# A conformer convolution layer on eight cores: fewer split weight chunks, more taps and totals on ScalarE and GpSimd

## The chip, the cores and the metric

The kernel runs on the 8 cores of one Trainium2 chip (dies of cores 0 to 3 and 4 to 7), each on its own 256 tokens; nothing is exchanged. The metric is the device time of the slowest core in microseconds, as a median of runs. The median before is 282.02 us (281.99 to 282.29, 3 runs).

## What is computed

One layer with the convolution mixer, then a final RMSNorm. Width 1024, inner width 2048, 2048 tokens, everything float32.

```
hn = rmsnorm(x, norm_g)
a, b, gate = split(hn @ w_in, 3)          # w_in: 1024 x 6144
v = a * sigmoid(b)
v = causal_dwconv(v, w_dw) + b_dw         # 31 taps for each of 2048 channels
v = layernorm(v, ln_g, ln_b)              # over the 2048 channels
x = x + (silu(v) * silu(gate)) @ w_out    # w_out: 2048 x 1024
out = rmsnorm(x, final_g)
```

## The kernel before, in words

Channels lie on partitions, tokens along the free side. The inner width is 16 blocks of 128 channels, taken as 8 pairs. A core holds its 256 tokens and 30 before them (286 columns in all for A and B, which the convolution needs; 256 for the gate).

**Chunks.** The input product is 48 chunks, each one block of A, B or gate: 8 matmuls over the 1024 rows, into one of 4 PSUM banks (`u`). `ORDER` is G0, then for each pair B, A, B, A, and one gate chunk after each pair from pair 1 on (the first pair has none); the remaining eight gates stand last. So pair p from 1 on takes five chunks: 5 to 9, 10 to 14, ..., 35 to 39, and chunks 40 to 47 are gates. Each engine has its own program, written out by a loop over these chunk numbers ("steps"); semaphores tie them together.

**Two kinds of product.** A chunk in `FULL` multiplies float32 weights as they came (L816). Any other chunk is split (L824): ScalarE rounds the weights to a high half `w_hi` (L416), the low half `w_lo` is made, and TensorE does three reduced-precision products, hi*hi, hi*lo and lo*hi. `w_lo` is made in one of two ways: VectorE subtracts (`make_lo`, L549), or ScalarE writes the negated high half (L419) and GpSimd issues a DMA that adds the weights from memory to it (`add_lo`, L742). Before, 12 chunks are full and 36 split, 20 of these with VectorE's low half and 16 with the DMA's. The halves are made `LOOK` steps ahead. Weights land in `RAW` buffers, the halves in `SPLIT` slots. The 16 rows of w_out are always split by VectorE.

**The convolution.** ScalarE drains B (sigmoid, L431) and the gates (L435); VectorE multiplies A with it into `v` (L558). Of the 31 taps of a block, ScalarE computes the first `ACT_TAPS` as products, two beside each other in a buffer of 512 columns (L460, L463), and GpSimd adds these up (`add_products`, L754, and the two halves at last, L758); there are `PROD` = 4 buffers, so ScalarE waits for GpSimd where it is four fills ahead. VectorE does the other taps as multiply-adds into PSUM (`conv_tap`, L599) and merges both sums (L570). How many products and conv steps stand in each step is set by a planner, `paced`, which gives each step a budget (`ACT_STEP`, `DVE_STEP`) and subtracts fixed and unit costs; it also gives the steps of the squares (L469) and of the sums.

**LayerNorm.** A shift taken from the first two pairs is subtracted from the first three (L576) and folded into the first tap of the others. For each pair TensorE multiplies the centered block and its square with a matrix of 1/2048 (`add_sums`, L842, L846), 4 matmuls of 256 columns, each of which shows as two records; the last pair's come right after its merge. The last three input chunks (`LATE`) are run after these sums, and rstd is spread over the partitions in the midst of them (L794). Then VectorE and ScalarE normalise, apply silu and gate and split y, while TensorE does the output product (L873, 192 matmuls of 512 columns), and the tail adds x and normalises the rows.

## Time and profile before

| | |
|---|---|
| median of 3 runs | 282.02 us |
| profiled execution, its own time | 283.27 us |
| span of the slowest core (core 0) | 281.5 us |
| busy share of the span: TensorE, VectorE, ScalarE, GpSimd | 85%, 81%, 67%, 49% |
| chain that ended last, by engine: VectorE, TensorE | 53%, 25% |
| moved by DMA | 46.34 MB, mean 165 GB/s |

PE is TensorE, PEld its weight loads, DVE VectorE, ACT ScalarE, POOL GpSimd, SP SyncE. PEclk is the clock granted to TensorE as a share of full speed. The chain is followed back from the last instruction to what released each step. Float32 matmuls show as two records each. Timeline rows start with the start and the length in us; a row with "x10" is ten instructions in a run. A row of busy time reads: stretch, its length, then for PE, PEld, DVE, ACT and POOL the busy us and the instructions, then PEclk, the busy share of the DMA engines, GB/s.

### The profile page before, as it was taken

To read this page: it belongs to the slowest core of one execution; us is meant where nothing else is said; L and a number is where in the kernel's file an instruction comes from. 1 tells how busy PE (TensorE), PEld (TensorE's weight loads), DVE (VectorE), ACT (ScalarE), POOL (GpSimd) and SP (SyncE) were. 2 spreads that over 40 slices of the span, in tenths; PEclk is the share of its full clock that TensorE was granted. 3 is DMA by queue.
4 is the path that set the end of the run, shared out by engine and by line. 5 is a ranking of instruction groups with operands and counts; after the bars stand their busy time and mean duration, and the time that the engine had idled before them with its cause. 6 is when DMAs were issued, how large, how long until landed. Compare 5 with 4: busy or idle time off the path is not lost.

```text
span 281.5 us, 3981 instructions; the slowest of 8 cores (270.1 to 281.5 us)
## 1 busy us (share of the span) xinstructions
PE 239.8 (85%) x1336; PEld 216.8 (77%) x1336; DVE 228.2 (81%) x449; ACT 188.0 (67%) x349; POOL 137.5 (49%) x128
## 2 busy tenths in 40 slices
PE   0379949999989699999998989995169899999991
PEld 0367949999989599989998978883058788888880
DVE  0459374899999999999999999999977399984043
ACT  3137874799999969899999969841036468662121
POOL 2400213398998987977999999980001000000000
PEclk9999986999999799999999999886658888888887
DMA  6972999659978989688407912422002299900011
GB/s 150 291 244 64 281 285 295 194 134 240 278 169 232 249 241 232 158 223 190 110 2 181 343 55 88 123 110 75 0 3 75 75 316 331 365 35 0 0 75 75
DMA packets 13556, 46.34 MB, mean 165 GB/s; under 512 B 1632, under 2 KB 1888, under 8 KB 13536
## 3 DMA queue, kind: packets, MB, share of 16 engines
q1 hardware_dynamic: 11232, 37.71, 40.5%
q0 software_dynamic: 2304, 8.39, 16.6%
q8 instruction: 10, 0.16, 0.2%
q14 instruction: 10, 0.08, 0.1%
HBM read 45.04 MB, written 1.05 MB: 164 GB/s over the span
## 4 chain that ended last, share of the span: by engine, by line
DVE 53%; PE 25%; DMA 8%; issue 6%; ACT 5%; SPq 2%; DVEq 0%; POOLq 0%; POOL 0%; ACTq 0%
DVE acc L599 35%; PE u L873 16%; DVE w_lo L549 10%; PE u L816 5%; DMA w_raw<-w_in_dram 4%; DMA w_lo<-w_in_dram 4%; PE u L824 3%; ACT w_hi L416 2%; DVE conv L570 2%; DVE v L558 2%; DVE acc L596 1%; DVE h L632 1%; PE bc_ps L842 1%; ACT w_lo L419 1%; DVE conv L576 1%
## 5 line engine op out<-in xcount | busy, mean ns | idle before, releaser
L599 DVE SCALAR_TENSOR_TENSOR acc<-v,wdw,acc 128x256 f32<-128x256 f32 x288 | 115.6, 476 | 0.0
L754 POOL TENSOR_TENSOR pacc<-pacc,prod 128x512 f32<-128x512 f32 x80 | 108.3, 1429 | 10.1 <-ACT prod L463 9.8
L824 PE MATMUL u<-h_hi,w_hi 128*128 128x286 f32 (+1 forms) x288 | 87.1, 303 | 5.4 <-DMA w_lo<-w_in_dram 5.4
L824 PE MATMUL u<-h_lo,w_hi 128*128 128x286 f32 (+1 forms) x288 | 85.4, 297 | 0.0
L824 PE MATMUL u<-h_hi,w_lo 128*128 128x286 f32 (+1 forms) x288 | 85.2, 296 | 0.0
L463 ACT ACTIVATE prod<-v,wdw 128x256 f32<-128x256 f32 x160 | 69.3, 509 | 4.9 <-POOL pacc L754 4.6
L549 DVE TENSOR_TENSOR w_lo<-w_raw,w_hi 128x1024 fp32r<-128x1024 f32 x36 | 59.1, 1653 | 14.9 <-ACT w_hi L416 14.9
L416 ACT ACTIVATE w_hi<-w_raw 128x1024 fp32r<-128x1024 f32 x52 | 54.5, 1056 | 10.1 <-DMA w_raw<-w_in_dram 8.5
L824 PEld LDWEIGHTS u<-h_hi,w_hi 128*128 128x128 f32 x288 | 55.5, 193 | 6.3 <-issue 6.0
L824 PEld LDWEIGHTS u<-h_lo,w_hi 128*128 128x128 f32 x288 | 55.5, 193 | 0.2
L824 PEld LDWEIGHTS u<-h_hi,w_lo 128*128 128x128 f32 x288 | 55.4, 192 | 0.0
L816 PE MATMUL u<-h,w_raw 128*128 128x256 f32 (+1 forms) x176 | 44.9, 417 | 2.0 <-DVE h L632 1.9
L816 PEld LDWEIGHTS u<-h,w_raw 128*128 128x128 f32 x176 | 36.5, 210 | 9.2 <-issue 2.3
L770 POOL TENSOR_TENSOR stat<-stat 128x1 f32<-128x1 f32 x2 | 1.1, 547 | 63.9 <-DVE stat L715 63.9
L742 POOL DMA_DIRECT2D w_lo<-w_in_dram x16 | 14.4, 901 | 34.5 <-ACT w_lo L419 34.2
L873 PE MATMUL u<-w_hi,y_hi 128*128 128x512 f32 x64 | 27.8, 434 | 0.8 <-ACT gate L435 0.8
L873 PE MATMUL u<-w_lo,y_hi 128*128 128x512 f32 x64 | 27.7, 433 | 0.0
L873 PE MATMUL u<-w_hi,y_lo 128*128 128x512 f32 x64 | 27.7, 433 | 0.0
L842 PE MATMUL bc_ps<-conv,ones_e 128*128 128x256 f32 x32 | 10.6, 463 | 12.1 <-DVE conv L570 11.9
L842 PEld LDWEIGHTS bc_ps<-conv,ones_e 128*128 128x128 f32 x32 | 6.8, 227 | 14.2 <-DVE conv L570 12.9
L873 PEld LDWEIGHTS u<-w_hi,y_hi 128*128 128x128 f32 x64 | 13.9, 218 | 4.0 <-ACT gate L435 1.2
L419 ACT ACTIVATE w_lo<-w_raw 128x1024 fp32r<-128x1024 f32 x16 | 17.0, 1061 | 0.0
(68 smaller groups left out, 212.8 us busy)
## 6 DMA issues: line engine op xcount, KB each, us to landing
w_raw<-w_in_dram SPq DMA_DIRECT2D x48, 512.0 KB, 7.2
w_lo<-w_in_dram POOLq DMA_DIRECT2D x16, 512.0 KB, 7.4
w_raw<-w_out_dram SPq DMA_DIRECT2D x16, 512.0 KB, 6.7
x_sb<-xT_dram SPq DMA_DIRECT2D x4, 288.0 KB, 5.2
rows<-x_rows_dram SPq DMA_DIRECT2D x2, 512.0 KB, 8.8
out_dram<-rows SPq DMA_DIRECT2D x4, 256.0 KB, 2.0
fin_g<-final_g_dram SPq DMA_DIRECT2D x1, 512.0 KB, 7.5
wdw<-w_dw_dram SPq DMA_DIRECT2D x1, 248.0 KB, 9.5
```

The lines of the kernel that those rows point to most:

```text
L416: nc.scalar.activation(part(w_hi, nth_split(i) % SPLIT, D), part(w_raw, i % RAW, D), ACT.Copy)\
L419: nc.scalar.activation(part(w_lo, nth_split(i) % SPLIT, D), part(w_raw, i % RAW, D), ACT.Copy, scale=-1.0).then_inc(neg_set, 1)
L463: nc.scalar.activation(dst, tap(c, k), ACT.Copy, scale=weight(c, k)).then_inc(prod_ready, 1)
L549: nc.vector.tensor_tensor(part(w_lo, slot, D), part(w_raw, i % RAW, D), part(w_hi, slot, D).bitcast(f32), ALU.subtract).then_inc(lo_set, 1)
L558: nc.vector.tensor_tensor(part(v, blk, T)[:, FIRST:T], u[i % UBANKS][:, FIRST:T], part(sig, blk % 2, T)[:, FIRST:T], ALU.mult).then_inc(v_ ...
L599: nc.vector.scalar_tensor_tensor(out=a, in0=tap(c, k), scalar=weight(c, k), in1=a, op0=ALU.mult, op1=ALU.add)\
L742: pool.dma_start(part(w_lo, slot, D), source(i), accum_op=ALU.add).then_inc(lo_added[slot], 16)
L754: nc.gpsimd.tensor_tensor(total, total, part(prod, fill % PROD, 2 * TOK), ALU.add)\
L816: last = nc.tensor.matmul(to, w_raw[:, at:at + P], hk(h if i else xg, k, lo), start=k == 0, stop=k == KD - 1)
L824: last = nc.tensor.matmul(to, stationary(w, i, k), hk(hp, k, lo), start=k == 0 and n == 0, stop=k == KD - 1 and n == 2)
L842: nc.tensor.matmul(mean_bc, ones_e[:, :], part(conv, 2 * p + side, TOK), start=p == 0 and side == 0, stop=p == PAIRS - 1 and side == 1, sk ...
L873: last = nc.tensor.matmul(u[2 * t + b][:, :], y_parts[y][:, t * P:(t + 1) * P], w[:, at:at + BANK], start=k == 0 and n == 0, stop=last_k a ...
```

## The change

Full precision now covers all B and gate chunks: 32 chunks full, 16 (the A chunks) split. Of these, the first two have their low half from VectorE and 14 from the DMA. ScalarE takes 14 taps of each block in pairs 0 to 6 and 12 in pair 7, instead of 12 everywhere; VectorE 17 (19 in pair 7) instead of 19. The products of pair 0 are made and added block by block, not alternately, and block 0's may start once its own v is there. GpSimd keeps running totals of the centered pairs 0 to 5 and of their squares (`add_totals`); TensorE then sums the totals and pairs 6 and 7, in three groups just ahead of the last three chunks, where there were eight groups through the stage. Buffers, look-ahead and the planner's budgets change too.

```diff
-FULL_CHUNKS = (0, 1)
-FULL_GATES = tuple(range(6, 16))
-ACT_TAPS = 12
-DVE_TAPS = TAPS - ACT_TAPS
-ADDS = ACT_TAPS // 2
-ACT_STEP, DVE_STEP = 3.4, 3.4
-LOOK = 4
-RAW, SPLIT, PROD, PACC, SQ, UBANKS = 6, 7, 4, 6, 4, 4
-LO_BY_DMA = tuple(range(6, 3 * BLOCKS, 2))
+ACT_TAPS = (14, 14, 14, 14, 14, 14, 14, 12)
+DVE_TAPS = tuple(TAPS - taps for taps in ACT_TAPS)
+ADDS = tuple(taps // 2 for taps in ACT_TAPS)
+TOTAL_PAIRS = 6
+ACT_STEP, DVE_STEP = 3.7, 3.7
+LOOK = 6
+RAW, SPLIT, PROD, PACC, SQ, UBANKS = 10, 5, 4, 6, 4, 4
+LO_BY_DMA_FROM = 2
...
-FULL = [i < N_IN and (i in FULL_CHUNKS or ORDER[i][0] == PART_G and ORDER[i][1] in FULL_GATES) for i in range(N_ALL)]
+FULL = [i < N_IN and ORDER[i][0] != PART_A for i in range(N_ALL)]
...
 def lo_on_dve(i):
-    return i not in LO_BY_DMA
+    return i >= N_IN or ORDER[i][1] < LO_BY_DMA_FROM
...
+def couples_of(p):
+    if p == 0:
+        return [(j, s) for s in range(2) for j in range(ADDS[p])]
+    return [(j, s) for j in range(ADDS[p]) for s in range(2)]
...
+def act_ready(n):
+    p, _, s = COUPLES[n // 2]
+    return AT[PART_A, 2 * p + (s if p == 0 else 1)] + (1 if p == 0 else 2)
...
-SUM_STEP = [step + 1 for step in SQUARE_STEP]
+TOTAL_STEP = [step + 2 for step in SQUARE_STEP]
...
+            def add_totals(p):
+                if p == 1:
+                    wait_centered(pool, 0)
+                else:
+                    pool.wait_ge(total_c_set, p - 1)
+                wait_centered(pool, p)
+                nc.gpsimd.tensor_tensor(total_c[:, :], part(conv, 0, 2 * TOK) if p == 1 else total_c[:, :],
+                                        part(conv, p, 2 * TOK), ALU.add).then_inc(total_c_set, 1)
+                pool.wait_ge(squared, p + 1)
+                if p > 1:
+                    pool.wait_ge(total_s_set, p - 1)
+                nc.gpsimd.tensor_tensor(total_s[:, :], part(sq, 0, 2 * TOK) if p == 1 else total_s[:, :],
+                                        part(sq, p % SQ, 2 * TOK), ALU.add).then_inc(total_s_set, 1)
...
             for i in range(N_IN - LATE):
                 project(i)
                 if i == SHIFT_STEP:
                     sum_for_shift()
-                for p in range(PAIRS):
-                    if SUM_STEP[p] == i:
-                        add_sums(p)
-            for p in range(PAIRS):
-                if SUM_STEP[p] >= N_IN - LATE:
-                    add_sums(p)
+            pe.wait_ge(total_c_set, TOTAL_PAIRS - 1)
+            add_columns(TOTAL_PAIRS - 1, total_c, total_s)
+            for p in range(TOTAL_PAIRS, PAIRS):
+                wait_centered(pe, p)
+                last = add_columns(p, part(conv, p, 2 * TOK), part(sq, p % SQ, 2 * TOK))
+            last.then_inc(sums_done, 1)
```

`add_columns(p, means, squares)` issues two matmuls over the two halves of `means`, waits for the totals of squares or the pair's square, and issues two more over `squares`. By the planner's numbers the totals of pairs 1 to 5 stand after GpSimd's adds of steps 25, 26, 29, 34 and 39, the products of pair 7 start at step 40, and the merge of pair 7 is planned for step 45 (before: past the last step).

## Rows read from the trace of the kernel before

**Rows 1.** spans of all cores and their mean granted clock: the slowest
```profile
core 0: 281.5 us, clock 0.895
```

**Rows 2.** chain of waits, 204 us to the output product: start, length, what
```profile
205.91 0.42 DVE conv L570
...
224.53 44.39 PE u L873 x168
```

**Rows 3.** chain of waits from 50 to 206.4 us, shares by line
```profile
by line: DVE acc L599 62.1%; DVE w_lo L549 18.4%; issue 4.7%; DVE conv L570 3.4%; DVE v L558 2.8%; DVE acc L596 2.6%; ACT w_hi L416 1.3%; DVE conv L576 1.1%; ACT prod L463 1.0%; DVE acc L593 1.0%; PE u L824 0.7%; ACT w_lo L419 0.6%; PE bc_p
```

**Rows 4.** timeline of TensorE, 20 to 42 and 160 to 178 us
```profile
25.10 0.50 PE L824 MATMUL u<-h_hi,w_hi 128*128 128x286 f32 x1
...
37.76 0.30 PE L824 MATMUL u<-h_hi,w_lo 128*128 128x286 f32 x1
41.88 0.58 PE L824 MATMUL u<-h_hi,w_hi 128*128 128x286 f32 x1 [3.82 <-DMA w_lo<-w_in_dram]
...
162.90 3.62 PE L816 MATMUL u<-h,w_raw 128*128 128x256 f32 x16
...
169.22 9.05 PE L816 MATMUL u<-h,w_raw 128*128 128x256 f32 x40
```

**Rows 5.** the page's 40 slices, TensorE's busy tenths
```profile
PE   0379949999989699999998989995169899999991
```

**Rows 6.** timeline of VectorE to 80 us
```profile
18.80 1.22 DVE L549 TENSOR_TENSOR w_lo<-w_raw,w_hi 128x1024 fp32r<-128x1024 f32 x1 [0.43 <-ACT w_hi L416]
...
55.86 5.98 DVE L549 TENSOR_TENSOR w_lo<-w_raw,w_hi 128x1024 fp32r<-128x1024 f32 x1 [1.03 <-ACT w_hi L416]
...
74.74 3.61 DVE L599 SCALAR_TENSOR_TENSOR acc<-v,wdw,acc 128x256 f32<-128x256 f32 x9
```

**Rows 7.** timeline of GpSimd, 50 to 195 us
```profile
70.23 4.80 POOL L754 TENSOR_TENSOR pacc<-pacc,prod 128x512 f32<-128x512 f32 x3 [0.62 <-ACT prod L463]
74.98 0.83 POOL L742 DMA_DIRECT2D w_lo<-w_in_dram  x1
...
75.58 5.29 POOL L754 TENSOR_TENSOR pacc<-pacc,prod 128x512 f32<-128x512 f32 x4
...
130.19 14.51 POOL L754 TENSOR_TENSOR pacc<-pacc,prod 128x512 f32<-128x512 f32 x10 [1.84 <-ACT prod L463]
...
161.71 12.41 POOL L754 TENSOR_TENSOR pacc<-pacc,prod 128x512 f32<-128x512 f32 x10
174.03 1.47 POOL L758 TENSOR_TENSOR pacc<-pacc 128x256 f32<-128x256 f32 x2
```

**Rows 8.** groups of instructions, forms apart: count, busy, mean ns, idle before
```profile
L549 DVE TENSOR_TENSOR w_lo<-w_raw,w_hi 128x1024 fp32r<-128x1024 f32 x36 | 59.1, 1653 | 14.9 <-ACT w_hi L416 14.9
```

**Rows 9.** timeline of ScalarE to 80 us
```profile
16.06 1.06 ACT L416 ACTIVATE w_hi<-w_raw 128x1024 fp32r<-128x1024 f32 x1 [6.09 <-DMA w_raw<-w_in_dram]
17.71 1.06 ACT L416 ACTIVATE w_hi<-w_raw 128x1024 fp32r<-128x1024 f32 x1 [0.60 <-DMA w_raw<-w_in_dram]
...
75.94 2.52 ACT L463 ACTIVATE prod<-v,wdw 128x256 f32<-128x256 f32 x6
```

**Rows 10.** busy time in two stretches, core 0
```profile
60.00:174.00 114.00, 108.76 (x752) 104.53 (x752) 114.00 (x238) 106.23 (x215) 103.75 (x88) 0.99 0.69 181
180.00:190.00 10.00, 10.00 (x40) 8.48 (x39) 10.00 (x26) 4.96 (x11) 9.15 (x9) 0.81 0.33 106
```

**Rows 11.** split matmuls (L824) alone, TensorE only: core 0, then core 2
```profile
66.00:72.00 6.00, 6.00 (x51) 6.00 (x50) 1.00 0.95 255
...
66.00:72.00 6.00, 6.00 (x45) 6.00 (x44) 0.81 0.92 246
```

**Rows 12.** busy time in a stretch, core 4
```profile
60.00:174.00 114.00, 108.54 (x752) 104.18 (x752) 114.00 (x245) 107.47 (x219) 105.16 (x90) 1.00 0.74 185
```

**Rows 13.** busy time in two stretches, core 2
```profile
60.00:174.00 114.00, 114.00 (x718) 110.48 (x717) 110.77 (x241) 103.07 (x208) 99.75 (x85) 0.81 0.69 180
...
226.00:268.00 42.00, 37.81 (x167) 30.98 (x165) 29.84 (x40) 20.12 (x33) 1.09 (x2) 1.00 0.43 141
```

More of the change, by code:

```diff
@@ L111, with adds_of @@
 TAP, MERGE, CENTER = "tap", "merge", "center"
+def couples_of(p):
+    if p == 0:
+        return [(j, s) for s in range(2) for j in range(ADDS[p])]
+    return [(j, s) for j in range(ADDS[p]) for s in range(2)]
+def adds_of(p):
+    if p == 0:
+        return [(j, s) for s in range(2) for j in range(1, ADDS[p] + 1)]
+    return [(j, s) for j in range(1, ADDS[p] + 1) for s in range(2)]
+COUPLES = [(p, j, s) for p in range(PAIRS) for j, s in couples_of(p)]
+COUPLE_AT = {couple: n for n, couple in enumerate(COUPLES)}
+ADD_ORDER = [(p, j, s) for p in range(PAIRS) for j, s in adds_of(p)]
+ADD_AT = {add: n for n, add in enumerate(ADD_ORDER)}
+FILLS = [(p, j, s) for p, j, s in COUPLES if j]
+FILL_AT = {couple: n for n, couple in enumerate(FILLS)}
 def conv_order():
@@ L119, in conv_order @@
     for p in range(PAIRS):
-        for n in range(2 * DVE_TAPS):
+        for n in range(2 * DVE_TAPS[p]):
             order.append((TAP, p, n // 2, n % 2))
@@ L155, in adds_ready @@
     done = 0
-    while done < 2 * ADDS * PAIRS:
-        p, j, side = done // (2 * ADDS), done % (2 * ADDS) // 2 + 1, done % 2
-        if 2 * ACT_TAPS * p + 4 * min(j, ADDS - 1) + 2 * side + 2 > products:
+    while done < len(ADD_ORDER):
+        p, j, side = ADD_ORDER[done]
+        if 2 * COUPLE_AT[p, min(j, ADDS[p] - 1), side] + 2 > products:
             break
@@ L167, in dve_ready @@
     if what == MERGE:
-        return next((i + 2 for i in range(N_IN) if ACT_UNTIL[i] >= 2 * ACT_TAPS * (p + 1)), N_IN)
+        return next((i + 2 for i in range(N_IN) if ACT_UNTIL[i] >= 2 * COUPLE_AT[p, ADDS[p] - 1, 1] + 2), N_IN)
     return AT[PART_A, 2 * p + 1] + 1
@@ L347, in adds_through @@
         def adds_through(p, j, side):
-            return 2 * ADDS * p + 2 * (j - 1) + side + 1
+            return ADD_AT[p, j, side] + 1
         def taps_through(p, j, side):
-            return 2 * DVE_TAPS * p + 2 * j + side + 1
+            return 2 * sum(DVE_TAPS[:p]) + 2 * j + side + 1
         def wait_centered(eng, p):
@@ L834, in sum_for_shift, with add_columns @@
                 last.then_inc(shift_bc, 1)
-            def add_sums(p):
-                wait_centered(pe, p)
-                if p == 0:
-                    pe.wait_ge(shift_set, 1)
+            def add_columns(p, means, squares):
+                first, last = p == TOTAL_PAIRS - 1, p == PAIRS - 1
                 for side in range(2):
-                    nc.tensor.matmul(mean_bc, ones_e[:, :], part(conv, 2 * p + side, TOK),
-                                     start=p == 0 and side == 0, stop=p == PAIRS - 1 and side == 1, skip_group_check=True)
-                pe.wait_ge(squared, p + 1)
+                    nc.tensor.matmul(mean_bc, ones_e[:, :], part(means, side, TOK), start=first and side == 0,
+                                     stop=last and side == 1, skip_group_check=True)
+                if first:
+                    pe.wait_ge(total_s_set, TOTAL_PAIRS - 1)
+                else:
+                    pe.wait_ge(squared, p + 1)
                 for side in range(2):
-                    last = nc.tensor.matmul(sq_bc, ones_e[:, :], part(sq, 2 * (p % SQ) + side, TOK),
-                                            start=False, stop=p == PAIRS - 1 and side == 1, skip_group_check=True)
-                last.then_inc(square_used, 1)
+                    done = nc.tensor.matmul(sq_bc, ones_e[:, :], part(squares, side, TOK), start=False,
+                                            stop=last and side == 1, skip_group_check=True)
+                return done
             for i in range(N_IN - LATE):
```

46 lines of the change are left out of this document (27 added, 19 removed).

## The prediction

> **What bounds the kernel now.** I read five views in this order: spans of all cores, the chain of waits, the groups of instructions, windows with the granted clock, and the timelines of GpSimd, VectorE, ScalarE and TensorE. The profiled run took 283.27 us with a slowest span of 281.5 us [rows 1], so 1.77 us lie around the span; its median sister runs took 282.02, 1.25 less. I sum against the profiled run and take the same difference off 282.02.
>
> The end of the chain is read first [rows 2]. VectorE merges the last conv block at 205.91 + 0.42 = 206.33. TensorE then makes the pair's LayerNorm sums and runs the last three gate chunks around the spread of rstd, and the output product starts at 224.53. From conv done to output start is 18.2 us; from output start to the end of the span 281.5 - 224.5 = 57.0 us. Before 206.33 the chain is VectorE: 62.1% of 50 to 206 us is L599 taps, 18.4% (29 us) L549, the low halves of the weights [rows 3]. Yet the last A chunk, which feeds the last pair, left TensorE at 162.9, when the next gate chunk began [rows 4]. So 43 us lie between the last input of the convolution and its last output: VectorE lags, and TensorE idles for it (5 and 1 in the 28th and 29th slice of 7 us [rows 5]).
>
> Two side facts matter. L549 takes 1.2 us when GpSimd is quiet (at 18.80) and 5.98 us, at 55.86, beside GpSimd's adds [rows 6]; GpSimd's own adds take 12.41/10 = 1.24 us each end to end where VectorE runs only taps, and 14.51/10 = 1.45 where L549 runs too [rows 7]. The Trainium skill (SBUF — State Buffer, section Who interferes with whom) says a VectorE operation with two SBUF inputs and a GpSimd operation that reads SBUF exclude each other for a whole instruction; by that rule, the trace agrees: L549 has two SBUF inputs, while the taps have one (acc lies in PSUM) and disturb nobody.
>
> **The change, engine by engine.** The input stage has a rotation: B, A, B, A, gate for each pair of blocks, chunks 10 to 14 for pair 2, and so on to chunk 39. I cost one rotation on each engine.
>
> *VectorE.* Leaves: 18 of 20 input L549 (16 of them in the loop) at 1.2 to 6 us; the 59.1 us of the group over 36 [rows 8] less the 18 that stay at 1.22 leave 37 us. Taps go from 304 to 276; 9 taps take 3.53 us ([rows 6], 3.61 with the pipeline's end), 0.39 each: 11 us less. New rotation: 34 x 0.39 + two merges 0.7 + two products for v 0.75 = 14.8 us, plus some 0.5 of short waits: 15.3.
>
> *ScalarE.* Leaves 22 weight passes (52 down to 30 in the input) of 1.05 us; products rise from 192 to 220 at 2.52/6 = 0.42 [rows 9]. New rotation: 28 x 0.42 + 0.2 for the two with bias + two sigmoids and a gate 0.9 + two A chunks x 2 x 0.97 = 3.9 + a square 0.6 = 17.4 us.
>
> *GpSimd.* Adds of 512 columns go from 80 to 94, with 10 more for the totals; DMA issues from 16 to 14, each holding the queue about 0.6 us (74.98 to 75.58 [rows 7]). Rotation: 12 x 1.24 + 1.4 for two short ones (1.47, [rows 7]) + 1.2 = 17.5 us. The totals cost 2 x 1.24 = 2.5 us per pair, 12.4 us in all, and the planner puts all five into steps 25 to 39.
>
> *TensorE.* A full-precision gate chunk is 16 records; 40 records took 9.05 us, 0.222 each with the last one's tail taken off, at a granted clock of 1.00, the 2.4 GHz level: 3.55 us. For a B chunk of 286 columns x 286/256 = 3.97 us. A split chunk: 96 records from 25.10 to 37.76, so 24 x 0.133 = 3.2 us [rows 4]. So B and gate chunks each get 0.7 us dearer (gate 2.85 by 256/286). Rotation at clock 1.00: 2 x 3.97 + 2 x 3.2 + 3.55 = 17.9 us. At a granted 0.81, which lies between the engine's two levels, 40 full-precision records took 10 us (180 to 190 us [rows 10]), 0.25 each, and six split microseconds hold 45 records on core 2 where core 0, at 1.00, has 51 [rows 11]: both 1.13 times longer, so 20.1 us. The LayerNorm sums shrink from 64 records to 24, about 0.25 us each: 6 us, all before the last three chunks.
>
> *Transfers.* A rotation moves 7 pieces of 0.52 MB in 17.9 to 20.1 us, 183 to 205 GB/s; the loop now runs at 181 on average [rows 10] and TensorE waits once for it, below, with room above. The deeper weight buffer (10) and the look-ahead of 6 let the first DMA-made low half start at once, so the stall of 3.82 us at 41.88 [rows 4] goes; if it stayed, add 3.8. Against that, VectorE's early L549 now ends with chunk 4 instead of 3, one load later (the rounding of two loads starts as they land, at 16.06 and 17.71, 1.65 apart [rows 9]), and h is queued behind it on VectorE: +1.7 us.
>
> *What is not in the trace.* An add of totals reads conv and sq instead of prod: same shape, so between 1.24 and 1.6 (4.80/3, [rows 7]); I take 1.24, since no two-input VectorE work is left in the loop. The changed order of the first pair only starts GpSimd earlier; nothing behind it: 0, at most 1 either way. GpSimd's new waits for centered blocks and squares hold back its adds behind them; VectorE's merges wait for those adds. The planner puts 2 to 3 chunks (7 to 12 us) between a merge and its total, so I cost 0 for them, up to 5 if GpSimd lags more than that.
>
> **The clock decides which engine is slowest.** At 1.00 TensorE (17.9), GpSimd (17.5, or 20.0 with totals) and ScalarE (17.4) are nearly equal; at 0.81 TensorE is (20.1). In the trace six cores (core 0 and core 4 stand for them, one of each die) ran at 0.99 to 1.00 from 60 to 174 us with mostly split chunks and were at 0.81 by 180, after the full-precision gate chunks had followed one another since 162.9; two cores of die 0 sat at 0.81 through the whole stretch (core 2) [rows 4, 10, 12, 13]. With two chunks in three in full precision from the start, I expect 0.81 on most cores from about the first rotation. The Trainium skill (TensorE: Matmul & The Clock Gate, section Seeing it yourself) says that a peak-current limiter takes a whole die to 13/16 of the clock once three of its cores run dense matmuls. The trace disagrees for split chunks (1.00 on cores of both dies with all eight dense); by that rule the time would be that of my forecast.
>
> **The sum (forecast).** Split chunks now start at 25.1 + 1.7 = 26.8. Chunks 2 to 9 (four split, three B, one gate) take 12.8 + 11.9 + 3.6 = 28.3: 55.1. Six rotations at 20.1: 175.7; the shift sums 2: 177.7. With the clock falling halfway through the first rotation instead of at its start, 1.1 less: 176.6. GpSimd: rotations of 17.5 fit; its totals leave it about 5 us behind (12.4 less 3 x 2.6), so pair 7 is added by 176.6 + 0.8 + 5 + 13.8 (10 x 1.24 + 1.4) = 196.2, merged by 197. TensorE's next five gate chunks end at 196.6 too: the convolution no longer makes it wait. Sums 6, three gate chunks 12, spread and gate 1.3: output starts at 215.9. The output stage stays at 0.81: + 57.0 = 272.9 of span against 281.5, 8.6 less; 282.02 - 8.6 = 273.4. I say **273**. From the end of the last A chunk to the output start the path shrinks from 61.6 us (224.5 - 162.9) to 43.3 (215.9 - 172.6), 18 less; 10 of these come back ahead of it (172.6 against 162.9), as dearer rotations at the lower clock.
>
> **Rivals.**
> *The clock stays at 1.00 until the gate chunks.* For it: six cores before [rows 10, 12] and single full-precision chunks that did nothing. Six rotations of 17.9: 164.5 with the shift. Now GpSimd is the bound: totals leave it 11 us behind, so pair 7 ends at 164.5 + 0.8 + 11 + 13.8 = 190.1, conv done 190.9, then the old 18.2 and 57.0: span 266, time 266.6. If the output stage also runs at 1.00 (core 2, at 1.00, has 167 records in 37.81 us, 0.226 each; core 0, at 0.81, 168 in 44.39, 0.264 [rows 2, 13]; 192 records in the output) up to 7 less: 259.6.
>
> *GpSimd becomes the bound and gives all back (slower).* One mechanism: its adds stay at the disturbed price. At 1.45 a rotation is 12 x 1.45 + 2.6 = 20.0; from 55.9 six rotations, totals 14.5 and a last pair of 15.9 end at 206.3, merge 207: 0.7 past today's, so the span is 282.2 and the time 282.7. It decides from 1.44 us an add; at 1.6 it would be 296. For it: the rows at 70 and 130 us [rows 7], and GpSimd will now add without pause. Against: an L549 ran beside each of them, which leaves the loop, and the row at 161.71 shows 1.24 with VectorE busy on taps.
>
> *It does not take load off the path.* The merge of the last pair could still be late because VectorE's order is unchanged. But 15.3 us a rotation is under every other engine's; only if v came late would it lag, and then TensorE is the bound. I give it little.
>
> **Chances.** Forecast 0.55 (its own range 269 to 278: half a rotation of clock, 0 to 4 us of stalls); clock at 1.00 for long 0.30; GpSimd bound at the disturbed price 0.09; a small or no gain from mishaps between 0.06. The range 260.5 to 279.5 leaves out the third and the fastest corner of the second. This kernel can tell about 0.2% (0.56 us) from no change: faster 0.88, same 0.03, slower 0.09.
>
> **What would show it.** Right: PEclk 8 from about the 9th slice on; TensorE busy 9 in every slice up to the output, without that 5 and 1; 512-column adds at 1.3 us mean; conv done near 197; output start near 216 and 57 us from there. Wrong: adds above 1.4 us mean, a chain that runs through GpSimd, PEclk 9 up to the 22nd slice, or a rotation above 20.5 us with TensorE waiting for weights.

## The result and the profile after

The changed kernel takes 268.03 us (median of 4 runs, 267.54 to 268.37). The kernel before took 282.0 us beside it (4 runs, 280.17 to 282.29). The ratio is 0.9534, with a 95% interval of 0.9476 to 0.9593. The profiled execution took 267.54 us, its slowest core (core 7) spanned 265.7 us, so 1.8 us lie around the span, as before. In many executions some cores are granted 0.81 of TensorE's clock for a long stretch and others are not, so below I compare cores with the same granted clock, and the time of a kernel is that of its slowest core.

The page of the changed kernel, slowest core: busy time, two rows of the forty slices (6.6 us each), the chain that ended last by engine and by line.

```profile
PE 238.5 (90%) x1136; PEld 204.7 (77%) x1136; DVE 182.8 (69%) x403; ACT 179.3 (67%) x355; POOL 159.9 (60%) x150
...
PE   0277999999999999999999998399999899999990
...
PEclk9997999999999999999999999778888888888886
...
PE 57%; POOL 19%; issue 11%; DMA 4%; ACT 4%; SPq 2%; DVE 1%; DVEq 0%; POOLq 0%; ACTq 0%
PE u L865 28%; PE u L923 17%; POOL pacc L782 13%; PE u L873 9%; DMA w_raw<-w_in_dram 4%; POOL total_c L796 2%; POOL total_s L801 2%; POOL w_lo L770 1%; PE bc_ps L889 1%; PE bc_ps L896 1%; SPq L414 1%; ACT pacc L488 1%; ACT prod L491 1%; POOL pacc L786 1%; PE bc_ps L881 1%
```

VectorE, which carried the chain before [rows 3], now has 1% of it. TensorE has 57% and GpSimd 19%, with "issue" beside it, most of which are the gaps between two linked adds. The clock stays at 9 (full, with a dip in the fourth slice) up to the 25th slice, then 7 and 8 to the end. The one hole in TensorE's row is the 3 in the 26th slice, just where the clock falls.

The groups of core 7: busy us, mean ns of one, idle of the engine before them and what ended it.

```profile
L782 POOL TENSOR_TENSOR pacc<-pacc,prod 128x512 f32<-128x512 f32 x94 | 123.0, 1724 | 4.4 <-ACT prod L491 3.1
L627 DVE SCALAR_TENSOR_TENSOR acc<-v,wdw,acc 128x256 f32<-128x256 f32 x260 | 104.4, 482 | 0.0
L491 ACT ACTIVATE prod<-v,wdw 128x256 f32<-128x256 f32 x188 | 80.8, 498 | 18.5 <-POOL pacc L782 18.5
L577 DVE TENSOR_TENSOR w_lo<-w_raw,w_hi 128x1024 fp32r<-128x1024 f32 x18 | 21.9, 1224 | 16.5 <-ACT w_hi L446 16.5
L598 DVE TENSOR_TENSOR conv<-acc,pacc 128x256 f32<-128x256 f32 x16 | 6.7, 424 | 26.2 <-POOL pacc L786 26.2
```

Eighteen low halves are left on VectorE at 1.22 us each, where 36 cost 59.1 us before [rows 8]. VectorE's merges (L598) now wait 26.2 us for GpSimd, and ScalarE's products wait 18.5 us for the buffers that GpSimd empties. GpSimd's adds wait 4.4 us in all. GpSimd is the bound of the stage. Its last stretch in the timeline of core 7 (start, length, instructions in a run; the records of neighbours overlap, so the 1.83 of the first row is 1.25 to the next start):

```profile
156.74 1.83 POOL L796 TENSOR_TENSOR total_c<-total_c,conv 128x512 f32<-128x512 f32 x1
157.99 1.81 POOL L801 TENSOR_TENSOR total_s<-total_s,sq 128x512 f32<-128x512 f32 x1
159.22 15.19 POOL L782 TENSOR_TENSOR pacc<-pacc,prod 128x512 f32<-128x512 f32 x12
173.93 1.84 POOL L786 TENSOR_TENSOR pacc<-pacc 128x256 f32<-128x256 f32 x2
175.29 1.68 POOL L796 TENSOR_TENSOR total_c<-total_c,conv 128x512 f32<-128x512 f32 x1
176.52 1.68 POOL L801 TENSOR_TENSOR total_s<-total_s,sq 128x512 f32<-128x512 f32 x1
177.75 12.66 POOL L782 TENSOR_TENSOR pacc<-pacc,prod 128x512 f32<-128x512 f32 x10
190.03 1.73 POOL L786 TENSOR_TENSOR pacc<-pacc 128x256 f32<-128x256 f32 x2
```

From one pair's totals to the next is 18.55 us (156.74 to 175.29), and it goes from one into the next without a gap. TensorE was done with the last A chunk at 158; GpSimd ends the last pair at 191.76, 34 us later. VectorE follows at once:

```profile
191.79 0.42 DVE L598 TENSOR_TENSOR conv<-acc,pacc 128x256 f32<-128x256 f32 x1 [0.25 <-POOL pacc L786]
```

The convolution ends at 192.2; before, it ended at 206.3 [rows 2]: 14.1 us. The output starts at 208.7 instead of 224.5, 15.8 earlier, and that is the whole difference of the spans (281.5 - 265.7 = 15.8). The rest shows in the chain of waits of core 7 between 150 and 212 us, in order of time (start, length, what):

```profile
166.57 1.76 POOL pacc L782
...
168.77 0.49 ACT prod L491
169.26 0.33 ACT sq L497
...
169.69 0.39 ACT sig L461
...
170.13 18.33 PE u L865 x64
188.46 1.05 PE bc_ps L889 x4
...
194.76 4.72 PE u L865 x18
...
208.68 3.41 PE u L923 x12
```

At 164.8 TensorE has no free PSUM bank. The drain of the last B chunk (sig, L461) stands on ScalarE behind products, and these stand behind GpSimd's adds, so TensorE idles until 170.13 (5.29 us in its timeline). After this pause it is granted 0.50 up to about 176 us, then the full clock to about 180, then 0.81: 64 records take 18.33 us, 0.286 each. The LayerNorm sums are three groups of two rows, 188.46 to 194.76, 6.3 us; two of them need no last pair and start before the last merge. The third starts at 192.66, when the merge has been done for 0.45 us, so TensorE, held up by the pause and the lower clocks, and GpSimd arrive there nearly together; on core 4 of after_again (below), where the clock came back to 1.00, TensorE waits 2.83 us for the last merge. The clock by stretches on core 7 (busy us and number of records of PE, PEld, DVE, ACT, POOL, granted clock, DMA share, GB/s):

```profile
60.00:174.00 114.00, 108.71 (x585) 95.59 (x584) 86.45 (x219) 96.55 (x210) 112.98 (x100) 0.98 0.70 190
170.00:175.00 5.00, 4.87 (x12) 3.89 (x13) 4.38 (x11) 4.97 (x11) 5.00 (x6) 0.50 0.00 2
176.00:180.00 4.00, 4.00 (x21) 3.51 (x20) 4.00 (x11) 2.35 (x7) 4.00 (x4) 1.00 0.36 133
209.00:252.00 43.00, 43.00 (x165) 35.56 (x164) 30.44 (x37) 23.27 (x34) 0.00 (x0) 0.81 0.42 123
```

GpSimd is busy in 112.98 of 114 us. The output stage stayed at 0.81, between the engine's levels of 1.2 and 2.4 GHz; core 0 before had 0.81 there too (226 to 268 us). The second of my cases (clock at full until late, GpSimd the bound) describes this profile; the forecast's (0.81 from the first rotation, TensorE the bound) does not.

### The profile page after: what moved, and what is told of

The parts are those of the page before. It is cut to its first block, busy times and chain, and to the rows that moved or that the text cites. A ratio compares the mean times of both kernels' runs of the same rounds, so it can differ in the third digit from the quotient of the medians.

```text
span 265.7 us, 3567 instructions; the slowest of 8 cores (264.4 to 265.7 us)
## 1 busy us (share of the span) xinstructions
PE 238.5 (90%) x1136; PEld 204.7 (77%) x1136; DVE 182.8 (69%) x403; ACT 179.3 (67%) x355; POOL 159.9 (60%) x150
## 3 DMA queue, kind: packets, MB, share of 16 engines
HBM read 44.00 MB, written 1.05 MB: 170 GB/s over the span
## 4 chain that ended last, share of the span: by engine, by line
PE 57%; POOL 19%; issue 11%; DMA 4%; ACT 4%; SPq 2%; DVE 1%; DVEq 0%; POOLq 0%; ACTq 0%
PE u L865 28%; PE u L923 17%; POOL pacc L782 13%; PE u L873 9%; DMA w_raw<-w_in_dram 4%; POOL total_c L796 2%; POOL total_s L801 2%; POOL w_lo L770 1%; PE bc_ps L889 1%; PE bc_ps L896 1%; SPq L414 1%; ACT pacc L488 1%; ACT prod L491 1%; POOL pacc L786 1%; PE bc_ps L881 1%
## 5 line engine op out<-in xcount | busy, mean ns | idle before, releaser
L865 PE MATMUL u<-h,w_raw 128*128 128x286 f32 (+1 forms) x496 | 125.1, 412 | 8.6 <-ACT sig L461 5.3
L865 PEld LDWEIGHTS u<-h,w_raw 128*128 128x128 f32 x496 | 98.6, 201 | 29.4 <-ACT sig L461 5.7
L627 DVE SCALAR_TENSOR_TENSOR acc<-v,wdw,acc 128x256 f32<-128x256 f32 x260 | 104.4, 482 | 0.0
L491 ACT ACTIVATE prod<-v,wdw 128x256 f32<-128x256 f32 x188 | 80.8, 498 | 18.5 <-POOL pacc L782 18.5
L446 ACT ACTIVATE w_hi<-w_raw 128x1024 fp32r<-128x1024 f32 x32 | 33.5, 1049 | 15.8 <-PE u L923 8.1
L873 PE MATMUL u<-h_hi,w_hi 128*128 128x286 f32 x128 | 40.7, 318 | 0.0
L873 PE MATMUL u<-h_hi,w_lo 128*128 128x286 f32 x128 | 37.6, 294 | 0.0
L873 PE MATMUL u<-h_lo,w_hi 128*128 128x286 f32 x128 | 37.5, 293 | 0.0
L577 DVE TENSOR_TENSOR w_lo<-w_raw,w_hi 128x1024 fp32r<-128x1024 f32 x18 | 21.9, 1224 | 16.5 <-ACT w_hi L446 16.5
L598 DVE TENSOR_TENSOR conv<-acc,pacc 128x256 f32<-128x256 f32 x16 | 6.7, 424 | 26.2 <-POOL pacc L786 26.2
L873 PEld LDWEIGHTS u<-h_hi,w_hi 128*128 128x128 f32 x128 | 24.1, 188 | 0.8
L873 PEld LDWEIGHTS u<-h_lo,w_hi 128*128 128x128 f32 x128 | 24.0, 188 | 0.8
L873 PEld LDWEIGHTS u<-h_hi,w_lo 128*128 128x128 f32 x128 | 24.0, 188 | 0.0
## 6 DMA issues: line engine op xcount, KB each, us to landing
out_dram<-rows SPq DMA_DIRECT2D x4, 256.0 KB, 2.2
```

The costliest lines, as they stand in the source:

```text
L446: nc.scalar.activation(part(w_hi, nth_split(i) % SPLIT, D), part(w_raw, i % RAW, D), ACT.Copy)\
L491: nc.scalar.activation(dst, tap(c, k), ACT.Copy, scale=weight(c, k)).then_inc(prod_ready, 1)
L577: nc.vector.tensor_tensor(part(w_lo, slot, D), part(w_raw, i % RAW, D), part(w_hi, slot, D).bitcast(f32), ALU.subtract).then_inc(lo_set, 1)
L598: nc.vector.tensor_tensor(part(conv, c, TOK), dve_sum(p, side), part(pacc, c % PACC, 2 * TOK)[:, 0:TOK], ALU.add).then_inc(conv_done, 1)
L627: nc.vector.scalar_tensor_tensor(out=a, in0=tap(c, k), scalar=weight(c, k), in1=a, op0=ALU.mult, op1=ALU.add)\
L865: last = nc.tensor.matmul(to, w_raw[:, at:at + P], hk(h if i else xg, k, lo), start=k == 0, stop=k == KD - 1)
```

## The experiments

Two questions stood open. What sets the clock: theory P says that a long run of full-precision chunks brings the 0.81; against it, that 0.81 comes whatever the weights' precision is. And what bounds the kernel where the clock is full: GpSimd, loaded by the moved taps and the totals, or something else; with it, which part of the change brought the 14 us. The runs came in three groups, each on one chip with the kernel before beside it (medians 279.1, 279.8 and 274.7 us). "At 1.00" is a core with a mean granted clock of 0.97 or more. The spans are those of the profiled execution, the median is over all runs of that kernel; where there was one run, it stands on that alone.

| run | chip, runs | median us | spans at 1.00 (clock 0.97 and up) | spans of cores with a long stretch at 0.81 |
|---|---|---|---|---|
| e1_taps12 | 1st, 6 | 272.3 | 246.9, 248.2 | 269.7 to 270.3 |
| e2_no_totals | 1st, 5 | 281.7 | 254.6 to 256.0 | 279.8, 279.9 |
| c1_before_gates_split | 1st, 1 | 285.0 | none (281.3 to 282.7, clock 0.93) | 280.7 to 283.2 |
| c2_after_all_full | 1st, 3 | 285.8 | 255.8 to 257.2 | 283.7, 283.8 |
| after_again | 2nd, 4 | 271.8 | 255.5 to 258.7 | 269.5 to 270.1 |
| v1_taps12_totals4 | 2nd, 6 | 275.3 | 248.8 to 250.0 | 272.9, 273.5 |
| p1_before_full | 2nd, 1 | 259.6 | 251.3 to 257.8 | none |
| p2_before_taps14 | 2nd, 1 | 281.2 | none (271.9 to 279.2, clock 0.93 to 0.94) | none |
| v2_taps12_early_h | 3rd, 8 | 246.3 | 243.3 to 244.1 | 266.9, 267.3 |
| e3_taps12_no_totals | 3rd, 1 | 258.2 | 254.7 to 256.4 | none |
| before_again | 3rd, 2 | 276.9 | none (269.5 to 272.8, clock 0.95 to 0.96) | none |
| o1_after_old_order | 3rd, 1 | 260.8 | 257.2 to 259.0 | none |

**e1_taps12: the changed kernel with the old share of taps.** ScalarE and GpSimd get 12 taps of each block, as before.

```diff
-ACT_TAPS = (14, 14, 14, 14, 14, 14, 14, 12)
+ACT_TAPS = (12,) * 8
```

> The changed kernel with 12 taps on ScalarE in every pair (19 on VectorE), as before; all else of the change stays. Theory A, GpSimd sets the pace from the fifth pair on and makes the last merge late (192 us in the changed kernel): 14 adds of 512 columns go, 14 x 1.24 = 17 us less on GpSimd; VectorE gets 28 taps more, 11 us, but has about 26 us of waits for GpSimd to take them into; TensorE (17.9 us a rotation at the full clock) becomes the bound, so the last merge moves from 192 to about 178 to 182 and the time falls by 8 to 14 us, to 254 to 260. Theory B, VectorE or the fixed order is the bound: the time rises by 5 to 11 us, to 273 to 279. Theory C, TensorE is already the bound: within 2 us of 268.

Median 272.27 us, but cores 6 and 7 spanned 248.2 and 246.9 at clocks of 0.984 and 0.998, the other six about 270 at 0.885. In five of the six executions some cores had the 0.81; the sixth, with all cores at 0.984 and more, took 250.59. Theory A had the last merge about right (182.0 and 183.3 at 1.00, for 178 to 182), but its 254 to 260 us fits neither the five executions of 272 to 273 nor the one of 250.59. Windows from 60 to 174 us, first of core 7:

```profile
60.00:174.00 114.00, 114.00 (x618) 100.76 (x617) 104.94 (x268) 92.75 (x201) 107.95 (x96) 1.00 0.74 198
```

and core 1 in the same stretch:

```profile
60.00:174.00 114.00, 114.00 (x531) 97.77 (x531) 92.74 (x235) 84.96 (x183) 93.89 (x84) 0.81 0.72 174
```

Both are the same program in the same execution. At 1.00, TensorE never pauses (114.00 of 114), where the changed kernel's core 7 had 108.71, and the hole at 164 us is gone. The last merge on core 7 starts at 182.0 instead of 191.8. VectorE's merges wait 11.6 us for GpSimd instead of 26.2. So two taps more on ScalarE and GpSimd cost 9 us where the clock is full (last merges at 182.0 and 183.3 against 190.7 to 192, spans of 247 to 248 against 255.5 to 258.7). At 0.81 TensorE is the bound in both (after_again 269.5 to 270.1, e1 269.7 to 270.3) and the share of taps is worth nothing.

**e2_no_totals: the sums of each pair on TensorE again, taps as in the changed kernel.** The same diff, beside e1's, makes e3_taps12_no_totals.

```diff
-                for p in range(1, TOTAL_PAIRS):
-                    if TOTAL_STEP[p] == i:
-                        add_totals(p)
...
+                for p in range(PAIRS):
+                    if SUM_STEP[p] == i:
+                        add_columns(p, part(conv, p, 2 * TOK), part(sq, p % SQ, 2 * TOK))
```

> The changed kernel without the totals on GpSimd: TensorE sums each pair's centered blocks and squares through the stage, as before (64 records in place of 24). Theory A, GpSimd is the bound: 10 adds of 1.24 us go, 12.4 us less on GpSimd; TensorE gets 40 records of 0.22 us, 9 us more, five pairs of them inside the stage, 1.8 us a rotation, so TensorE's rotation rises from 17.9 to 19.7 us. GpSimd's relief is then mostly eaten by TensorE: last merge 182 to 188, time 259 to 265. Theory C, TensorE is the bound: 5 to 9 us slower, 273 to 277.

> The changed kernel with 12 taps in every pair and no totals on GpSimd (TensorE sums every pair through the stage). Theory A, with 12 taps and no totals GpSimd has some 5 us of slack a rotation and TensorE is the bound at 17.9 + 1.8 = 19.7 us: last merge later than with totals (182), at 186 to 190, a core at clock 1.00 spans 252 to 256; so the totals are worth 4 to 8 us once the taps do not fill GpSimd, while with 14 taps they were worth about nothing. Rival, the totals cost as much as they give: 246 to 249.

Where the clock was full, e2 spanned 254.6 to 256.0 us and e3 254.7 to 256.4: the share of taps no longer matters. The last merges start at 187.8 to 189.2 in e2 and 187.9 to 189.5 in e3, at or just past the end of e2's 182 to 188 and inside e3's 186 to 190. The median of e2, 281.7, missed every theory: on two to four cores of each execution a long stretch at 0.81 made 280 us of it. The chain of waits of e2, core 4, 50 to 206 us, by line:

```profile
by line: PE u L859 62.9%; PE u L867 24.7%; PE bc_ps L890 4.6%; PE bc_ps L886 3.9%; PE u L917 1.5%; PE bc_ps L875 1.1%; issue 0.4%; ACT sq L497 0.4%; PE col_ps L837 0.4%; ACT gate L465 0.3%; ACTq L365 0.0%
```

GpSimd has no row in it: this is TensorE alone, and 8.5% of it (13 us) are the sums. So the totals are worth 255 - 247 = 8 us beside 12 taps (e3 against e1), and nothing beside 14 taps (e2 against after_again, 255.5 to 258.7), where they relieve TensorE and load the engine that is the bound.

**c1_before_gates_split and c2_after_all_full: what the precision does to the clock.** c1 is the kernel before, with only the last three gate chunks in full precision; c2 is the changed kernel with the A chunks from block 2 on in full precision as well.

```diff
-FULL_GATES = tuple(range(6, 16))
+FULL_GATES = (13, 14, 15)
```

> The kernel before with the gate chunks 6 to 12 split instead of in full precision (their low halves made the same way as the others'); only the last three gates stay full. It asks what brings the granted clock from 1.00 to 0.81 near 175 us. Theory P, a run of full-precision chunks does it: the clock stays at 1.00 until the last three gates, so no 0.81 before about 205 us. Theory Q, it comes with time or with the load so far, whatever the precision: 0.81 again at 165 to 185 us. The time itself: 7 more chunks for VectorE and ScalarE to split, 5 to 10 us slower than before, about 290.

```diff
-FULL = [i < N_IN and ORDER[i][0] != PART_A for i in range(N_ALL)]
+FULL = [i < N_IN and (ORDER[i][0] != PART_A or ORDER[i][1] >= 2) for i in range(N_ALL)]
```

> The changed kernel with the A chunks of blocks 2 to 15 in full precision too: no halves on ScalarE, no low half by DMA; only A0 and A1 are split. Theory P on the clock: with all chunks in full precision the fall to 0.81 comes well before 170 us. Theory Q: it comes at 165 to 185 us again. On the time, theory A (GpSimd is the bound): 14 DMA issues of 0.6 us leave GpSimd, 8 us, and TensorE's rotation rises by 2 x 0.8 to 19.4 us, about GpSimd's pace: last merge 184 to 190, time 260 to 268 with the clock as in the changed kernel. If the clock falls at once: 275 to 280.

P falls from both sides. Q, which looked for 0.81 at 165 to 185 us, falls with it: where 0.81 came, it came at 26 or 87 us, on the other cores never. The times: 285.0 for c1 (about 290 said), 285.8 for c2, above its 275 to 280. Window of c2, core 5, 60 to 174 us:

```profile
60.00:174.00 114.00, 114.00 (x487) 92.27 (x486) 89.02 (x226) 81.09 (x193) 106.67 (x93) 1.00 0.49 139
```

Nothing but full-precision records, without a pause, and the clock is 1.00 throughout; six cores of c2 have a mean clock of 0.988 to 0.996. c1, core 4, same stretch:

```profile
60.00:174.00 114.00, 114.00 (x755) 112.07 (x754) 111.42 (x222) 103.54 (x199) 94.27 (x82) 0.81 0.87 204
```

Here all is split and the clock is 0.81. Cores 4 and 5 of c1 had it from about 26 us, cores 6 and 7 from about 87, cores 0 to 3 never. c2 also gives the price of the lower clock for a stream of full-precision records: its core 7 at 0.81 has

```profile
60.00:174.00 114.00, 114.00 (x398) 88.44 (x397) 73.64 (x187) 66.68 (x161) 87.45 (x75) 0.81 0.38 112
```

398 records where core 5 has 487, a factor of 1.22. In mixed streams it is 618/531 = 1.16 (e1). A rotation with nothing split takes 18.9 us at 1.00 (gate drains at 114.36 and 133.23 on core 5), against 17.4 in the changed kernel (below): a full-precision A chunk is dearer than a split one, and c2's spans at 1.00 are no shorter for the work it takes off ScalarE. c1 shows the other end: more chunks with low halves to make, the last merge of core 0 at 215.2 against 205.9 before [rows 2].

**after_again and before_again: the two kernels on other chips.** Nothing is changed.

> The changed kernel as it is, on the same chip and in the same rounds as the others of this job. It gives the state of the clock and the marks of the stages to compare with. Where a core has the granted clock at 1.00 to its end, the last merge should be at 191 to 192 us as in the profiled run, and the span 6 to 7 us shorter than 265.7, about 257 to 259; where it is at 0.81 through the input, TensorE is the bound: last merge about 204, span about 272.

> The kernel before, profiled again on this chip, for marks at the clock that the others have here. A core at clock 1.00 throughout: last merge at 202 to 206 as in the first profile (VectorE is the bound, so TensorE's clock hardly counts before it), then 16 to 18 us and an output stage of 50: span 268 to 273.

after_again had a median of 271.81 us, a ratio of 0.9894 to the kernel before on that chip (0.9852 to 0.9937). Cores 2, 3, 6 and 7 spanned 270 at 0.884, the others 255.5 to 258.7. Its chain on core 2, 50 to 206 us:

```profile
by line: PE u L865 67.0%; PE u L873 29.3%; PE bc_ps L889 1.4%; PE bc_ps L881 1.3%; PE bc_ps L896 1.1%
```

TensorE alone: these four cores do what my forecast described. ScalarE's drains of the gate chunks show the rotation there, 20.63 us five times over:

```profile
123.11 0.38 ACT L465 ACTIVATE gate<-u 128x256 f32<-128x256 f32 x1 [1.88 <-PE u L865]
143.74 0.38 ACT L465 ACTIVATE gate<-u 128x256 f32<-128x256 f32 x1 [0.48 <-PE u L865]
```

and on core 4, at 1.00, first TensorE's own rotation (17.44 us), later GpSimd's (20.28), which has caught up with it:

```profile
53.89 0.38 ACT L465 ACTIVATE gate<-u 128x256 f32<-128x256 f32 x1 [4.73 <-PE u L865]
71.33 0.38 ACT L465 ACTIVATE gate<-u 128x256 f32<-128x256 f32 x1 [0.46 <-PE u L865]
...
150.75 0.36 ACT L465 ACTIVATE gate<-u 128x256 f32<-128x256 f32 x1
171.03 0.38 ACT L465 ACTIVATE gate<-u 128x256 f32<-128x256 f32 x1
```

In its profiled execution before_again spanned 269.5 to 272.8 us and had no stretch at 0.81 on any core (in the other one cores 6 and 7 had a mean of 0.87 and spanned 277), not even after the run of full-precision gate chunks that stood just ahead of the 0.81 in the trace on which I had argued. Core 0, two stretches:

```profile
180.00:190.00 10.00, 8.44 (x39) 6.80 (x37) 10.00 (x27) 5.11 (x11) 9.03 (x9) 1.00 0.39 110
230.00:268.00 38.00, 36.54 (x162) 29.92 (x160) 27.09 (x35) 20.24 (x32) 0.55 (x1) 1.00 0.48 162
```

So with the clock high on both, the change is worth about 270 - 257 = 13 us, close to the 14.1 by which the convolution ends earlier in the result. In the executions of the kernel before on these chips, cores with a mean clock of 0.86 to 0.90 spanned 272 to 279 us, the others 267.5 to 274: bound by VectorE, it loses about 6 us to the lower clock. The changed one is bound by TensorE then, loses 11 to 15 and spans 270, so on the second chip little was left of its gain.

**p1_before_full and p2_before_taps14: one part each, put into the kernel before.** p1 takes over only the choice of precisions and the low halves by DMA; p2 only 14 taps on ScalarE and GpSimd.

```diff
-FULL = [i < N_IN and (i in FULL_CHUNKS or ORDER[i][0] == PART_G and ORDER[i][1] in FULL_GATES) for i in range(N_ALL)]
+FULL = [i < N_IN and ORDER[i][0] != PART_A for i in range(N_ALL)]
...
-    return i not in LO_BY_DMA
+    return i >= N_IN or ORDER[i][1] < 2
```

> The kernel before with only the precision part of the change: B and gate chunks full, A split with 14 low halves by DMA; 12 taps, sums on TensorE through the stage, old order, buffers and budgets. Theory A (the gain is VectorE's freedom from the low halves): 16 of the loop's L549 go, some 30 us of VectorE; then GpSimd has no totals, and TensorE's rotation is 17.9 + 1.8 = 19.7 us, the bound: last merge 180 to 188, a core at clock 1.00 spans 246 to 256, so nearly the whole gain of the change or more. Rival (the gain needs the tap move and the totals too): last merge above 195.

```diff
-ACT_TAPS = 12
+ACT_TAPS = 14
```

> The kernel before with only the tap part: 14 taps on ScalarE and GpSimd in every pair, 17 on VectorE. Theory A: VectorE gets 32 taps, 12.5 us, off its path, but GpSimd gets 16 adds at the disturbed price of 1.3 to 1.45, 21 to 23 us, onto its own, which ended 17 us ahead of the last merge: the last merge moves from 203 to 206 down to about 197 to 203, 3 to 9 us at best. Rival (GpSimd is the bound at once): last merge later than 206 and the kernel slower.

p1 took 259.6 us in its one run, with all cores at 0.984 to 0.996 and spans of 251.3 to 257.8, none above the 255.5 to 258.7 of the full change on the same chip. Its last merges start at 184.6 to 191.2, on four cores later than the 188 said. p2 took 281.18 us in its one run, not less than the kernel before (279.76), and without a long stretch at 0.81: its cores spanned 271.9 to 279.2, those of the kernel before at 0.94 and more 267.5 to 273.2. Its last merges start at 205.7 to 212.5, so the rival (later than 206) held on seven cores of eight. The precisions are the change; the moved taps alone bring nothing, and cost some 5 us. The groups say why. p1, core 3:

```profile
L754 POOL TENSOR_TENSOR pacc<-pacc,prod 128x512 f32<-128x512 f32 x80 | 103.8, 1499 | 22.2 <-ACT prod L463 22.2
L549 DVE TENSOR_TENSOR w_lo<-w_raw,w_hi 128x1024 fp32r<-128x1024 f32 x18 | 21.5, 1221 | 7.7 <-ACT w_hi L416 7.7
```

and p2, core 4:

```profile
L549 DVE TENSOR_TENSOR w_lo<-w_raw,w_hi 128x1024 fp32r<-128x1024 f32 x36 | 66.2, 1852 | 14.6 <-ACT w_hi L416 14.6
```

With the low halves still on VectorE (x36, 1852 ns each), GpSimd adds up the three last pairs without a gap, its final halves start at 178.9, 195.1 and 211.1 us, and the last merge of core 4 at 212.5. In p1, GpSimd has 22.2 us to spare.

**v1_taps12_totals4: fewer totals as well.** Twelve taps and totals over pairs 0 to 3 only, so that GpSimd adds less and TensorE sums two pairs more at the end.

```diff
-TOTAL_PAIRS = 6
+TOTAL_PAIRS = 4
```

> The changed kernel with 12 taps on ScalarE in every pair and totals for pairs 0 to 3 only; TensorE sums pairs 4 to 7 from their own blocks ahead of the last three chunks (16 records more, 3.5 us, in time in which it waits for the last merge). Theory A, GpSimd is still the bound with 12 taps when the clock is at 1.00 (last merge 182): 4 adds fewer take 5 us off it, last merge 177 to 179, and a core at 1.00 all along ends 3 to 5 us earlier than the 247 to 248 of 12 taps with six totals. Theory B, TensorE is by then the bound: no change or up to 3 us slower than 247. Where the clock is at 0.81 in the input: TensorE is the bound and the extra sums cost up to 4 us against 270.

The gain did not come: 248.8 to 250.0 us at 1.00 against e1's 246.9 and 248.2. The last merge came 4 us earlier (start at 177.6 on core 2, 182.0 in e1), as meant, but the output started at 197.9 against 196.0. The chain of v1, core 2, runs through TensorE there: five groups of sums between 177.72 and 186.36, 8.6 us, of which e1 has 2 us behind its last merge.

```profile
177.72 0.86 PE bc_ps L889 x4
...
186.36 3.88 PE u L865 x18
```

With 12 taps GpSimd and TensorE are level, and work put from one on the other only changes which of them is last.

**v2_taps12_early_h: 12 taps, and h ahead of the last two look-ahead chunks.** The diff on top of e1, in ScalarE's and in VectorE's program:

```diff
-            for i in range(LOOK):
+            for i in range(4):
...
+            for i in range(4, LOOK):
+                make_lo(i)
```

> 12 taps on ScalarE in every pair, six totals, and the halves of chunk 4 made after h instead of ahead of it. It tests the start's term: in the changed kernel h begins at 20.75 us because VectorE waits there for the low half of chunk 4 (2.0 us of wait and 1.2 of work); in the kernel with only the precision change it begins at 17.4. If that wait is the cause, h begins at about 17.5 and everything behind it moves up by 3 us: last merge 179 where 12 taps alone had 182, a core at clock 1.00 spans 243 to 245 against 247 to 248. If the weights' landing is the limit instead (or TensorE makes it up), no change. By time: 247 to 250 where no core is at 0.81 early, about 268 to 270 where a core is.

Median 246.3 us (8 runs), ratio 0.8964 to the kernel before (0.8927 to 0.9002) by the executions without a long stretch at 0.81; it beats both kernels. Two of the eight executions took 269, the profiled one among them, with cores 4 and 5 at 0.88 and a span of 267; its other six cores are at 243.3 to 244.1. VectorE's timeline of core 2, first the low half, then h:

```profile
16.40 1.23 DVE L579 TENSOR_TENSOR w_lo<-w_raw,w_hi 128x1024 fp32r<-128x1024 f32 x1 [1.71 <-ACT w_hi L446]
17.54 1.41 DVE L662 TENSOR_TENSOR h<-xg,bc_ps 128x576 f32<-128x576 f32 x2
```

where after_again, core 4, has one low half more and a wait of 2.02 us in between:

```profile
19.61 1.23 DVE L577 TENSOR_TENSOR w_lo<-w_raw,w_hi 128x1024 fp32r<-128x1024 f32 x1 [2.02 <-ACT w_hi L446]
20.75 1.41 DVE L660 TENSOR_TENSOR h<-xg,bc_ps 128x576 f32<-128x576 f32 x2
```

h starts 3.2 us earlier, and the spans are 3 to 4 us shorter than e1's: the start passes undiminished to the end.

**o1_after_old_order: pair 0's products in the old order.** The changed kernel, with the products of the first pair alternating and started when both blocks are there.

```diff
-    if p == 0:
-        return [(j, s) for s in range(2) for j in range(ADDS[p])]
...
-    return AT[PART_A, 2 * p + (s if p == 0 else 1)] + (1 if p == 0 else 2)
+    return AT[PART_A, 2 * p + 1] + 2
```

> The changed kernel with the first pair's products in the order of the other pairs and started a pair at a time, as before. GpSimd's first add moves from 33 to about 45 us. If the early start is worth nothing, GpSimd catches up before the totals begin, since it idled from 53 to 58 us in the changed kernel: last merge at 191 to 193, span of a core at clock 1.00 255 to 259. Rival: GpSimd is the bound from there on and loses all of it: last merge 5 to 8 us later.

260.81 us, spans of 257.2 to 259.0, last merges at 192.6 and 194.2 on cores 0 and 2, against 190.7 and 191.9 on cores 4 and 0 of after_again. On another chip and by single profiles, the block-by-block order is worth about 0 to 2 us; more than that isn't resolved.

## Why the prediction came out as it did

I forecast 273 and the time is 268.03: the sign and the range hold, the mechanism that I called likeliest is not the one that set this time. That the range held is luck: it was wide enough (260.5 to 279.5) to take in the first rival's 266.6 as well.

**The step that failed is the clock.** I read that 0.81 followed a run of full-precision gate chunks and took the order of events for the cause. c2 (all in full precision at 1.00), c1 (split at 0.81) and before_again (the same gate chunks, no 0.81) show that the precision does not bring it. In the result's own profile all eight cores were at 1.00 from 26 us to 167 to 169, at 0.50 after TensorE's pause until 172 to 176, at 1.00 again, and at 0.81 only from 178 to 181 us on, when the input of the convolution was long done. The Trainium skill (TensorE: Matmul & The Clock Gate, section Seeing it yourself) names a peak-current limiter that takes a whole die to 13/16 and holds it while the load lasts. By that rule core 0 and core 2 of after_again would show the same clock; they show 1.00 and 0.81 through the same input stage, and core 2 is back at 1.00 in the output with TensorE as dense as before, so these runs disagree on the whole die and on the end, and agree on the level.

**The first rival held (the clock at 1.00 until the gate chunks, GpSimd the bound).** It said 266.6; the profiled run took 267.5. Its parts: last conv at 190.9, measured 192.2; from there to the output 18.2, measured 16.5, since the last pair's sums, 3.8 us in the kernel before at a clock of 0.50 (core 0, shown below), took 2.1 us at 0.81; output start 209.1, measured 208.7; from there to the end 57.0, measured 57.0. GpSimd's rotation with totals 20.0, measured 20.28 in the gate drains of after_again; TensorE's 17.9, measured 17.44. Two misses in it cancel: TensorE ended chunk 39 at about 161.3 us (the first half of the 7.07 us from 157.77) and not at 164.5, and GpSimd was then, by the same sum, 16 us behind and not 11, so its end came 1.7 us late (191.8 for 190.1).

```profile
206.37 2.08 PE bc_ps L842 x4
208.45 1.71 PE bc_ps L846 x4
```

**The forecast's own sum, where its condition was met.** On core 2 of after_again, at 0.81: the clock fell as soon as the first split chunks began, not after 55 us, which put chunk 9 at 59.1 instead of 55.1; six rotations of 20.63 instead of 20.1 add 3.2 us; the last merge starts at 203.6 instead of 197. The output starts at 219.1 instead of 215.9, and takes 50.7 instead of 57.0 us, since the clock is back at 1.00 there. Span 269.8 against 272.9 said: two errors of 3 and 6 us of opposite signs. That TensorE is the bound at 0.81 was right. The mis-sized term is the rotation at 0.81. I priced it at 1.13 of one at 1.00 [rows 10, 11]; it is 20.63/17.44 = 1.18, and c2 shows 1.22 for full-precision records alone. My 0.25 us a record counted all records that touch a window of 10 us; by starts, four of 256 columns take 1.05 us at 0.81 (L889 in the result) and 0.86 at 1.00 (v1), 0.26 and 0.215 each, again 1.22.

**VectorE's relief** was right: taps and low halves at the prices taken (1224 ns the low half, taps 104.4 us for 260), and no chain through VectorE. The disturbance between L549 and the adds went with the low halves: 1221 ns in p1 and 1852 in p2, which keeps them. By the rule that I drew from the Trainium skill (SBUF — State Buffer, section Who interferes with whom), this is what should be left when the two-input VectorE operation leaves the loop; the trace agrees.

**GpSimd giving all back** at 1.45 an add was wrong on the price: 12 adds take 14.7 us from the first start to that of the next operation (159.22 to 173.93), 1.23 each, against 1.24 assumed.

**The start** was costed at +1.7 us; h started at 20.7 in the result's profile on core 4 against 19.2 before, +1.5. What I missed is that B in full precision leaves one low half fewer ahead of h, and so brings h forward: p1, with the old look-ahead of 4, has it at 17.4. The look-ahead of 6 gave that back and more, 3.3 us in all, and v2 recovers it.

**What I costed at nothing.** The first pair's order: about right (o1). GpSimd's new waits: right, it never idled for them. Not seen at all: that GpSimd's lag would reach TensorE through ScalarE's queue, 5.3 us at 164.8. It cost little: on core 4 of after_again, with the same pause and the clock back at 1.00 from 173 us, the chain from 155 us to the last merge is GpSimd's operations and the gaps between them. In the result, with 0.81 after it, it used up TensorE's slack: TensorE came to the last pair's sums 0.45 us after the merge.

**What I didn't ask** is whether each part of the change earned its place. My sum priced the bundle. At 1.00 the precisions give all of the gain, the moved taps take 9 to 10 us of it back, the totals give 8 only if the taps stay at 12, and the later h takes 3. e3 differs from p1 by the buffers, the look-ahead, the budgets and the first pair's order together: 254.7 to 256.4 us against 251.3 to 257.8, so no gain shows from these, one run each and on different chips.

## What to carry over

Where a change gives work to three engines, sum up each engine for each part alone: the part that moves work to the engine that becomes the bound has a negative price even when the bundle wins. An event that follows another in one trace (here the clock after the full-precision chunks) is one observation; look for the same stretch on the other cores before a forecast rests on it. And of whatever stands in a queue ahead of the first use of a shared input, ask what else could stand behind it.
